# Moving the gather of the next expert pair into the last up chunk of a mixture of experts

### Which function is being tuned?

```python
def swiglu(h, w_gate, w_up, w_down):
    return (jax.nn.silu(h @ w_gate) * (h @ w_up)) @ w_down

def moe_swiglu(h, w_router, b_router, we_gate, we_up, we_down):
    logits = (h @ w_router).astype(F32) + b_router.astype(F32)
    top_v, top_i = lax.top_k(logits, TOP_K)
    gates = jax.nn.softmax(top_v, axis=-1)
    comb = jnp.sum(jax.nn.one_hot(top_i, N_EXPERTS, dtype=F32) * gates[..., None], axis=-2)
    out = jnp.zeros(h.shape, F32)
    for e in range(N_EXPERTS):
        out = out + comb[..., e:e + 1] * swiglu(h, we_gate[e], we_up[e], we_down[e]).astype(F32)
    return out.astype(h.dtype)
```

### What does the change do?

The eight gather steps for the next pair, with the copies of their blocks, move from the eight steps of D1 to the eight steps of U2, which comes just ahead of it. The first of them now waits until the low part of the transposed chunk has been read from the shared banks (`turned_lo`); the transpose of the selection stays in D1 and waits for all gathered copies. On ScalarE the gathered block 2q is copied ahead of the split of piece i + 4, block 2q + 1 behind it (ahead of it in the last piece), and the copy of the transposed selection ahead of the split.

```diff
@@ ScalarE @@
-                if kind == "D" and c == 1 and main:
-                    if q == 0:
-                        sel_turned(n, e)
-                    if e % 2 and e < NE - 1:
-                        for k in (2 * q, 2 * q + 1):
-                            gathered(8 * (e // 2 + 1) + k, e // 2 + 1, k, 256)
...
+            def gather_next(e, k):
+
+                if e % 2 and e < NE - 1:
+                    gathered(8 * (e // 2 + 1) + k, e // 2 + 1, k, 256)
+
             for i, (kind, e, c, q, last, follows) in enumerate(MAIN):
+                gathers = kind == "U" and c == 2
+                if kind == "D" and c == 1 and q == 0:
+                    sel_turned(e, e)
+                if gathers:
+                    gather_next(e, 2 * q)
+                    if last:
+                        gather_next(e, 2 * q + 1)
                 if i + NHI < len(MAIN):
                     piece_hi(i + NHI, None, 0, MAIN[i + NHI][0], MAIN[i + NHI][2])
+                if gathers and not last:
+                    gather_next(e, 2 * q + 1)
                 after_piece(i, 0, e, True, e, kind, c, q, last, follows)
@@ TensorE @@
-                            if main and kind == "D" and c == 1:
+                            if main and kind == "D" and c == 1 and k == 0:
+                                if e % 2 and e < NE - 1:
+                                    pe.wait_ge(sem("h_ready"), 8 * (e // 2 + 2))
+                                turn_sel(e)
+                            if main and kind == "U" and c == 2 and e % 2 and e < NE - 1:
+                                p = e // 2 + 1
                                 if k == 0:
-                                    turn_sel(e)
-                                if e % 2 and e < NE - 1:
-                                    p = e // 2 + 1
-                                    if k == 0:
-                                        pe.wait_ge(sem("sel_ready"), p + 1)
-                                    elif k == 1:
-                                        pe.wait_ge(sem("selT_ready"), n + 1)
-                                    if k >= 2:
-                                        pe.wait_ge(sem("h_ready"), 8 * p + k - 1)
-                                    gather(p, k, 256)
+                                    pe.wait_ge(sem("sel_ready"), p + 1)
+                                    pe.wait_ge(sem("turned_lo"), n * 3 + 2)
+                                if k >= 2:
+                                    pe.wait_ge(sem("h_ready"), 8 * p + k - 1)
+                                gather(p, k, 256)
```

### Where does the old version spend its time?

The page is one execution under the profiler, slowest core; times in us unless marked ns, Lnnn a source line. Parts: engine busy times, 40 slices in busy tenths (PEclk is TensorE's granted clock), DMA queues, the critical chain, the costliest instruction groups (busy, mean ns, idle before and its releaser), DMA issues.

```text
span 1809.8 us, 22005 instructions
## 1 busy us (share of the span) xinstructions
PE 1683.1 (93%) x8184; PEld 1300.2 (72%) x8184; DVE 1211.9 (67%) x1543; ACT 837.8 (46%) x875; POOL 134.2 (7%) x215
## 2 busy tenths in 40 slices
PE   5999999699999899878979999899999999899994
PEld 4665645499999676654658888788877888788883
DVE  1698534454443378973348889588887889688883
ACT  2114420233332321452227776567766676676761
POOL 3001101000000001535200000000000000000000
PEclk9999699899999999989979999999999999999997
DMA  8331212655553113552137999799988999799991
GB/s 285 140 94 41 60 59 73 230 165 180 182 178 129 45 42 86 145 137 66 41 150 278 334 397 318 267 332 372 356 296 306 322 389 318 272 362 329 381 323 48
DMA packets 174470, 385.84 MB, mean 213 GB/s; under 512 B 29574, under 2 KB 78855, under 8 KB 174234
## 3 DMA queue, kind: packets, MB, share of 16 engines
q1 hardware_dynamic: 166674, 367.78, 58.1%
q0 software_dynamic: 7696, 16.69, 3.4%
HBM read 377.55 MB, written 7.19 MB: 213 GB/s over the span
## 4 chain that ended last, share of the span: by engine, by line
PE 83%; SPq 4%; DVE 4%; ACT 4%; issue 3%; DMA 1%; POOL 1%; POOLq 0%; ACTq 0%; DVEq 0%
PE psum L1371 77%; SPq L734 3%; ACT parts L1306 1%; PE psum L2099 1%; ACT arena L946 1%; DVE parts L2876 1%; PE psum L1580 1%; DMA arena<-state_conv_b 1%; DVE arena L2920 1%; SPq L729 1%; SPq L731 1%; PE psum L1379 0%; PE psum L1534 0%; PE psum L1572 0%; ACT zone L1227 0%
## 5 line engine op out<-in xcount | busy, mean ns | idle before, releaser
L1371 PE MATMUL psum<-parts 128*128 128x512 f32 (+2 forms) x5076 | 1041.8, 367 | 34.6 <-DVE parts L2479 8.3
L1371 PEld LDWEIGHTS psum<-parts 128*128 128x128 f32 x5076 | 871.1, 189 | 193.1 <-issue 21.4
L2876 DVE TENSOR_TENSOR parts<-arena,parts 128x2048 fp32r<-128x2048 f32 (+1 forms) x280 | 603.8, 2168 | 128.8 <-ACT parts L1306 127.8
L1306 ACT ACTIVATE parts<-arena 128x2048 fp32r<-128x2048 f32 (+1 forms) x280 | 509.6, 1821 | 249.3 <-PE psum L1371 242.1
L1371 PE MATMUL psum<-arena 128*128 128x320 f32 (+13 forms) x1264 | 316.3, 410 | 5.9 <-ACT arena L946 2.0
L1371 PEld LDWEIGHTS psum<-arena 128*128 128x128 f32 (+3 forms) x1264 | 198.3, 186 | 113.5 <-issue 60.4
L1371 PE MATMUL psum<-arena,zone 64*32 64x128 f32 (+7 forms) x702 | 164.0, 402 | 2.2 <-ACT arena L946 1.4
L1371 PEld LDWEIGHTS psum<-arena,zone 128*128 128x128 f32 (+4 forms) x702 | 91.1, 161 | 64.3 <-issue 58.0
L1117 ACT ACTIVATE parts<-arena 128x1024 fp32r<-128x1024 f32 x66 | 67.4, 1057 | 98.8 <-PE psum L1371 98.8
L946 ACT ACTIVATE arena<-psum 128x512 f32<-128x512 f32 (+6 forms) x108 | 59.2, 590 | 97.6 <-PE psum L1967 33.2
L2479 DVE TENSOR_TENSOR parts<-arena,parts 128x1024 fp32r<-128x1024 f32 x66 | 78.6, 1222 | 22.2 <-ACT parts L1117 22.2
(11 more groups left out here) (387 smaller groups left out, 925.1 us busy)
## 6 DMA issues: line engine op xcount, KB each, us to landing
arena<-o_we_down SPq DMA_DIRECT2D x88, 1024.0 KB, 5.4
arena<-o_we_gate SPq DMA_DIRECT2D x64, 1024.0 KB, 6.1
arena<-o_we_up SPq DMA_DIRECT2D x64, 1024.0 KB, 5.5
arena<-o_we_gate SPq DMA_DIRECT2D x32, 768.0 KB, 4.4
arena<-o_we_up SPq DMA_DIRECT2D x32, 768.0 KB, 4.3
arena<-e_w_in SPq DMA_DIRECT2D x7, 2048.0 KB, 18.4
arena<-e_w_gate SPq DMA_DIRECT2D x11, 1024.0 KB, 5.4
arena<-e_w_up SPq DMA_DIRECT2D x11, 1024.0 KB, 8.0
```

The costliest lines, as they stand in the source:

```text
L1306: act.activation(hi_piece(i, words), raw_piece(i, words), ACT.Copy).then_inc(behind("piece_hi"), 1)
L1371: return pe.matmul(dst, w, m, start=start, stop=stop)
L2876: dve.tensor_tensor(lo_piece(i, words), raw_piece(i, words), hi_piece(i, words).bitcast(F32), ALU.subtract).then_inc(behind("piece_lo"), 1)
```

### What were the times without the change?

| | |
|---|---|
| three executions | 1828.35, 1832.39, 1809.99 us; median 1828.35 us |
| profiled execution | 1811.47 us, span 1809.8 us, mean granted TensorE clock 0.962 |
| TensorE matmuls (PE) | busy 1683.1 us, 93% of the span |
| TensorE weight loads (PEld) | 1300.2 us, 72% |
| VectorE (DVE) | 1211.9 us, 67% |
| ScalarE (ACT) | 837.8 us, 46% |
| chain that ended last | PE 83%, of it line 1371 (every matmul) 77% |

### Faster or slower?

New time over old: 0.989, so faster.

The changed kernel takes 1794.8 us (median of 20 executions, 1791.58 to 1818.6) against 1812.77 us for the kernel before (20 executions, 1808.38 to 1835.65): ratio 0.989, 95% interval 0.985 to 0.993. The executions of either kernel fall into two groups some 20 us apart (their middles are 1811.3 and 1832.4 us before, 1793.9 and 1817.0 after), and what sets them apart in the traces is a stretch of about 48 us at half the granted clock well before the mixture (from about 640 us), which is in the trace of the kernel after and not in the one of before; so the two are compared from the first gathered copy on (line 1312), where the change acts.

A forecast was written before the change was run, and what follows sets the result against it. The prediction took the mixture to be bound by TensorE, with few waits. Removing 16.9 us of waits and adding 7.1 gave about 10 us less, so 1818 from 1828.35 us; it predicted 1817 us, range 1797 to 1826.

The forecast's parts named there:

- the wait for the turned selection: Before the second gather of the middle down chunk, TensorE waits for ScalarE's copy behind a split: 7.2 us over three steps, removed.
- the one before the next gate: In front of the next expert's gate, TensorE waits for the last two gathered copies, behind a split: 7.1 us, removed.
- the small ones for gathered copies: Smaller waits for gathered copies sum to 3.3 us; up to 0.7 at the first gather stays, 2.6 goes.
- the wait that comes: The first moved gather waits for VectorE to take the transposed chunk's low part: 2.4 us, three times, 7.1 us added.
- no shortage of splits: Splits start later in the last up chunk, but VectorE was idle 111 us before its large splits: no new shortage.
- The feared way to slower: Four down pieces behind the gathers each wait about 1.8 us for late splits: 21 us, less 10 gained, giving 1839 us.
- the net of about 10 us: In the mixture, 16.9 us of waits removed against the added 7.1 us wait: about 10 us less.
- the term that the sum put at nothing: TensorE's busy time in the mixture: the change adds no matmul and no copy, and the sum counted only waits.
- the base: Whole-kernel time before the change, taken as the median of 1828.35 us; earlier executions also fell near 1810.

### Why was the prediction right about the direction and wrong about the size?

**Main cause.** The gain comes from the order of ScalarE's queue, and it came out larger than forecast because a stall of TensorE also lengthens the time in which it is busy: 9.8 us of idle time went, and 7.0 us of busy time with it. The copies out of the shared banks no longer stand behind the split of a later weight piece, which may only begin when TensorE has used the current one. With that order alone, in the old place, the stretch from the first gathered copy to the end fell from 859.0 to 836.1 us, below the 841.9 of the changed kernel; with the new place alone, and the copies behind the split, it was 855.6 us.

**Right: which waits go.** The prediction took three kinds of wait out: the wait for the turned selection (7.2 us), the one before the next gate (7.1) and the small ones for gathered copies (2.6), 16.9 us over three experts. All are gone from the trace after. The new place was not needed for it: with the new order in the old place the 16.9 us fell to 2.2.

**Right: the wait that comes.** It worked out that the first gather in the new place would stand 2.4 us for the low part of the transposed chunk, 7.1 us in all; the trace has 2.35 us, three times. With the gathers one weight piece later this wait fell to 0.8 us and the stretch from 841.9 to 835.9 us. So it was a real cost of the new place.

**Right: no shortage of splits.** TensorE has no new wait for VectorE's splits. The feared way to slower, in which each of the four down pieces behind the gathers waits 1.8 us for a late split, did not occur.

**Wrong: the net of about 10 us.** The failed step is the term that the sum put at nothing: it held only idle time and took TensorE's busy time as fixed, since the matmuls are the same. The idle time did fall by 9.8 us (43.4 to 33.6), but the gain in this stretch is 17 us, and 18 by the medians of 20 executions, as the busy time fell too, by 7.0 us, from 815.6 to 808.7. That has three parts.

The first is the clock. Before, the granted clock fell to 0.50 behind one stall in each of experts 1, 3 and 5; after, behind the stall of expert 5 only. A dip cost 1.4 to 1.6 us of busy time, so two fewer are 2.9 us. With ScalarE's order alone changed, or with the gathers one piece later, no stall of more than 0.8 us is left in these experts, and no dip.

The second is the stops themselves. With only the copy of the turned selection put ahead of the split, expert 1 still has four stops and happens to have no dip; from the transposes of the middle chunk to those of the last one TensorE is busy 38.99 us there, and for the same matmuls 38.04 us in the changed kernel with one stop: 0.95 us for three stops, 2.8 us in three experts. This is a measured difference of busy time; where within a stop it lies is not shown, and the profile models the ends of matmuls.

The third was luck, as far as the traces tell. The kernel before has a fourth dip near the end, behind a wait of 1.9 us that the change leaves as it is, and the trace after has none there: 1.5 us. A slightly longer stretch at half clock at the start of the mixture takes 0.3 back. The windows of granted clock were not read before the prediction; they show the dips.

**Wrong: the base.** The sum was taken from 1828.35 us, a median of three executions of which one had 1809.99. Over 20 executions the kernel before has a median of 1812.77 us. This was the larger part of the miss: the sum gave 1818 us and 1794.8 was measured, and of these 24 us the base is 15.6 and the size of the gain 8.2. The forecast range, down to 1797 us, allowed for a low base and not for a larger gain. With the base of 20 executions the forecast gain would have given 1803 us.

### What carries over to other kernels?

When an engine serves two purposes in program order, ask of each short copy that another engine waits for what it stands behind: here copies of 0.4 and 0.6 us cost TensorE up to 2.4 us each time, because the split ahead of it could start only when TensorE was done with a piece. Before moving work to another place, try the order in the queue at the old place; the new place brought a wait of its own (7.1 us) that the reordering alone did not. And price a stall of TensorE with what comes with it: in the three odd experts the granted clock and the stops themselves added 5.7 us to 9.8 us of idle time. Last, take the base from enough executions: the median of three was 15.6 us above that of twenty.

### What did the runs show of the hardware?

Stalls of TensorE of only 2.35 to 2.39 us, in a stretch where it is otherwise busy nearly all the time, were followed by a dip of the granted clock to 0.50 that cost 1.4 to 1.6 us of busy time. Not each one: in the five traces that have such stalls in the odd experts, 9 of 18 had a dip right behind them. After the change the wait of expert 1 has none and the one of expert 5 has one, in both traces of the changed kernel, with the same code. The Trainium skill, "TensorE: Matmul & The Clock Gate", section "What's actually happening", calls the window in which the gate watches TensorE "free-running", so that the same work can meet it at different points; half of the stalls being punished agrees with that, though no run here shifted the phase to show it.

Near the end every one of the seven traces has two waits of the last expert, of 1.9 and 2.4 us. Four traces have one dip there. In the kernel before, and with the gathers one piece later, it begins about 1 us after the wait of 1.9 us (at about 1775 to 1776 us); with ScalarE's order alone changed, and with only the copy of the selection moved, it stands right behind the one of 2.4 us. The two traces of the changed kernel and the one with the new place alone have none.

Stops of TensorE cost more than their idle time even where the granted clock does not fall. In the odd experts, from the transposes of the middle chunk to those of the last one, it has the same 204 matmuls in every kernel: with one stop among them it is busy 38.00 to 38.22 us (ten parts without a dip), with four stops 38.99 and with five 39.10 us (one part each).
